# Issuing two weight casts in the context mixers instead of in tile 3's forward slot

## The diff under test

Two casts from DRAM to DRAM, each reading 2 MB of f32 and writing 1 MB of bf16, are issued by GpSimd at steps 8 and 12 of the context mixers, and no longer at steps 22 and 24 of tile 3's slot.

```diff
             for s in range(34):
                 if s < 8:
                     rp(8 + s % 2, s // 2)
+                if s in (8, 12):
+                    ahead("mod", 14 + s // 4)
                 if s == 17:
                     q.wait_ge(*ve.by("car", 9, 7, 1))
                     send(stf_d[:, :], STF[:].rearrange("p a b -> p (a b)"), "stf")
...
             for t in range(3, 8):
                 for s in range(30):
-                    if t == 3 and s in (22, 24):
-                        ahead("mod", 16 + (s - 22) // 2)
                     if t == 7 and s in (27, 28):
                         cast("gu2", s - 27)
```

## The computation

```python
m = (silu(cond) @ w_mod + b_mod).reshape(cond.shape[0], 9, 1, 1024)
sh1, sc1, g1, sh2, sc2, g2, sh3, sc3, g3 = (m[:, i] for i in range(9))
x = x + 0.5 * g1 * swiglu(modulate(x, norm1, sh1, sc1), ff1_gate, ff1_up, ff1_down)
y, hf, hb = mixer(modulate(x, norm2, sh2, sc2), h0_f, h0_b, p)
x = x + g2 * y
x = x + 0.5 * g3 * swiglu(modulate(x, norm3, sh3, sc3), ff2_gate, ff2_up, ff2_down)
y = rms_norm(x, norm_f)
```

## The kernel as it stood

| what | value |
|---|---|
| time, median of 3 runs | 3828.59 us (3819.74 to 4402.91) |
| time of the profiled execution | 3824.73 us |
| span of its slowest core (core 5) | 3823.2 us |
| spans of cores 0 to 7 | 3810.1, 3796.0, 3806.1, 3820.6, 3791.6, 3823.2, 3822.2, 3803.3 us |
| PE (TensorE) busy | 3676.3 us, 96% |
| DVE, ACT, POOL busy | 53%, 50%, 16% |
| chain that ended last | PE 82%, DVE 6%, DMA 6%, ACT 3%, issue 3% |
| PE idle for `WR<-s_wd`, whole span, core 5 | 21.2 us in 4 waits, longest 12.0 |
| the same from 1090 to 1215 us, cores 0 to 7 | 3.0, 2.5, 3.0, 6.6, 0, 3.9, 6.0, 0.6 us |
| PE idle from 680 to 880 us, core 5, longest | 5.7 us for ACT `MXCB` |

### One profiled run, no edit

The page is one execution under the profiler, slowest core; times in us unless marked ns, Lnnn a source line. Parts: engine busy times, 40 slices in busy tenths (PEclk is TensorE's granted clock), DMA queues, the critical chain, the costliest instruction groups (busy, mean ns, idle before and its releaser), DMA issues.

```text
span 3823.2 us, 54967 instructions; the slowest of 8 cores (3791.6 to 3823.2 us)
## 1 busy us (share of the span) xinstructions
PE 3676.3 (96%) x17769; PEld 1687.7 (44%) x17769; DVE 2034.4 (53%) x3131; ACT 1925.9 (50%) x2932; POOL 629.4 (16%) x649
## 2 busy tenths in 40 slices
PE   5999997999999999999999999999999999999999
PEld 2444433444444444444444444444444444444445
DVE  4443775777575666553644444544444453544532
ACT  4225675666566676664642535435263453535431
POOL 1220342311232122110011011110101111011010
PEclk9999998999999999999999999999999999999999
DMA  9978767756788756778566555455564555546443
GB/s 306 318 241 222 190 172 184 195 181 177 242 231 264 229 187 228 225 204 210 130 205 217 200 183 202 168 196 189 196 210 157 201 187 187 204 167 222 164 162 128
DMA packets 130791, 772.07 MB, mean 202 GB/s; under 512 B 15728, under 2 KB 18960, under 8 KB 69776
## 3 DMA queue, kind: packets, MB, share of 16 engines
q1 hardware_dynamic: 90560, 629.84, 49.0%
q0 software_dynamic: 22672, 107.25, 12.4%
q10 hardware_dynamic: 17280, 31.46, 2.7%
HBM read 683.27 MB, written 141.58 MB: 216 GB/s over the span
## 4 chain that ended last, share of the span: by engine, by line
PE 82%; DVE 6%; DMA 6%; ACT 3%; issue 3%; POOL 0%; DVEq 0%; SPq 0%; ACTq 0%; POOLq 0%
PE PS L424 32%; PE PS L376 28%; PE PS L463 18%; PE PS L563 3%; DMA WR<-s_wd 1%; PE PS L472 1%; ACT L816 1%; DMA STG<-w_mod 1%; DMA STQ<-w_gu 1%; DVE ZTI L1474 1%; DMA WR<-w_gu 1%; DMA FWX<-s_wx 1%; DMA XG<-XA 1%; DMA WR<-w_wg 0%; DVE H L1315 0%
## 5 line engine op out<-in xcount | busy, mean ns | idle before, releaser
L424 PE MATMUL PS<-XM,WR 128*128 128x512 bf16 x5248 | 1168.0, 381 | 16.7 <-DMA WR<-w_gu 3.9
L424 PEld LDWEIGHTS PS<-XM,WR 128*128 128x128 bf16 x5248 | 513.9, 98 | 643.5 <-issue 33.4
L463 PE MATMUL PS<-H,WR 128*128 128x512 bf16 x3344 | 739.5, 382 | 24.3 <-DMA WR<-s_wd 21.2
L816 ACT ACTIVATE TMP<-PS 128x512 f32<-128x512 f32 x640 | 378.7, 598 | 748.0 <-PE PS L424 381.2
L1315 DVE TENSOR_TENSOR H<-TMP,PS 128x512 bf16<-128x512 f32 x440 | 298.8, 685 | 689.2 <-PE PS L424 348.1
L376 PE MATMUL PS<-HM,WR 128*128 128x512 bf16 x2304 | 531.2, 379 | 3.1 <-DMA WR<-w_wg 2.7
L1970 POOL TENSOR_TENSOR RS<-RS,SQT 128x512 f32<-128x512 f32 x228 | 319.5, 1402 | 1223.0 <-ACT SQT L816 1174.1
L463 PEld LDWEIGHTS PS<-H,WR 128*128 128x128 bf16 x3344 | 328.7, 98 | 427.1 <-issue 39.7
L816 ACT ACT_TABLE_LOAD x267 | 342.6, 1283 | 111.4 <-PE PS L376 42.6
L1324 DVE SCALAR_TENSOR_TENSOR XG<-PS,GH,XG 128x512 f32<-128x512 f32 (+1 forms) x232 | 168.7, 731 | 346.6 <-PE PS L463 244.5
L376 PEld LDWEIGHTS PS<-HM,WR 128*128 128x128 bf16 x2304 | 223.3, 98 | 264.3 <-issue 3.7
(11 more groups left out here) (217 smaller groups left out, 3771.2 us busy)
## 6 DMA issues: line engine op xcount, KB each, us to landing
WR<-s_gu SPq DMA_DIRECT2D x176, 1024.0 KB, 6.5
WR<-s_wd SPq DMA_DIRECT2D x128, 704.0 KB, 5.0
WR<-s_f SPq DMA_DIRECT2D x68, 1024.0 KB, 5.9
STQ<-w_gu SPq DMA_DIRECT2D x22, 1024.0 KB, 14.8
XG<-XA SPq DMA_DIRECT2D x10, 2048.0 KB, 10.8
WR<-s_wv SPq DMA_DIRECT2D x18, 1024.0 KB, 6.7
WR<-s_wu SPq DMA_DIRECT2D x18, 1024.0 KB, 6.0
yout<-XG SPq DMA_DIRECT2D x9, 2048.0 KB, 12.1
```

The costliest lines, as they stand in the source:

```text
L424: ins = e.matmul(b, lhsT=v[:, a, kc, jj * 128:(jj + 1) * 128], rhs=xm[:, kc, :], start=kc == 0, stop=kc == 7)
L463: ins = e.matmul(b, lhsT=p[:, j * 128:(j + 1) * 128], rhs=h[:, j, :], start=j == 0, stop=j == NJ - 1)
L816: e.activation(out=out, in_=in_, func=func, **kw).then_inc(*ac.did(*key))
```

## Forecast, written ahead of the run

TensorE, busy 96% of the span, was taken to set the time. 5.7 us gained less 1 us gave 4.7 on core 5; 4 us off 3824.73 us, staying near the median, led to 3822 us, 8 times in 10 within 3811 to 3833.

## Measured

About level: a run takes 0.28% more time than it did.

The change made the kernel slower, by more than the measurement is uncertain: the median is 3834.37 us against 3823.46 us for the kernel before in the same session, a ratio of 1.0028 with a 95% interval of 1.0017 to 1.0039, about 11 us. (Now and then one or both groups of four cores run at a lower granted clock, whatever the kernel; those executions, from 3880 us up, are left out of every ratio here but not out of the medians, and without them the two medians are 3833.54 and 3822.89 us.) The profiled execution took 3832.76 us; its slowest core is core 7.

The account below looks back on a forecast made before the run.

Parts of the forecast that it names:

- What bounds the kernel, and the gain: Tile 3's down projection: TensorE's 3.9 us wait for a load and 1.8 us of low clock go, 5.7 us on core 5.
- When the casts go out: Context mixers: both casts go out nearly together, around 808 us, since GpSimd's list holds nothing between them.
- the 6 MB of traffic fills a hole: Context mixers, 820 to 840 us: DMA engines are 27% busy, so the casts' traffic fits while TensorE stays fully busy.
- 1 us charged for late landings: Context mixers: loads of f1 pieces and two stores ahead of the gate mixing may land some microseconds late, charged 1 us.
- The other side: Mixers' step 10: VectorE waits for two stores delayed up to 18.1 us, TensorE at 850 us; 10 us net loss, 3835 us.
- The sum: Whole kernel: 5.7 - 1 = 4.7 us saved on core 5, about the same on the other two long cores, less elsewhere.

## Afterwards

### Why the prediction was wrong

**The main cause.** The change took 3834.37 us against 3823.46 us before, 0.28% slower, because the two casts, issued at 809 us, run beside two stores of the buffers `YG` and `ZB` to DRAM. The gating writes its results over these buffers, and VectorE wants them at about 821 and 822 us, but must wait for the stores to land. The stores (1 MB each, issued at 803 to 804 us) landed after 23.0 and 31.4 us on core 7, where they took 9.3 and 11.3 us in the kernel before; the second of them was late on all eight cores, 25.7 to 33.4 us, the first on two. VectorE stood 5.1 and 7.5 us before the gating's first two results (for the second store it waited on every core, 6.8 to 14.5 us, and before the change on none), TensorE stood 3.5 and 8.4 us behind it on core 7 (6.3 to 14.0 us for the longer wait on the other cores), and 16 matmuls right behind took 6.12 us instead of 3.47, 2.6 us more, with a granted clock of 0.57. With the same two casts issued behind the landings of these stores, and nothing else different, VectorE waited for neither store on any core, and the stretch from SyncE's last load ahead of the gating to the store of the final states took 42.7 us again on the median core, as in the kernel before; with the change it takes 56.9. This rests on the traces: the times of whole runs of that kernel spread too much to tell it from the change.

**What bounds the kernel, and the gain: right.** The prediction said that a moved DMA counts only where TensorE waits for a landing, and that the cast at 1142.7 us in tile 3's slot holds a down-projection load, at a price of 5.7 us on core 5. In the kernel after no core waits there for such a piece, and on core 7 none of the seven loads issued from 1115.7 to 1159.1 us takes over 5.9 us. With both casts left out, the kernel was 6.3 us earlier behind tile 3's slot on the median core, and 5.2 us at its end. The term has the right size.

**When the casts go out: right.** Both go out together, at 808.8 and 809.4 us, where 808 was forecast, since GpSimd's list holds nothing that separates the two steps.

**The step that failed: "the 6 MB of traffic fills a hole", with 1 us charged for late landings.** The prediction put the casts' 6 MB into the stretch from 820 to 840 us, where the DMA engines were 27% busy. The charge was 1 us; the stretch of the mixers named above took 14.2 us longer on the median core. The mean over a stretch misled: the hole begins behind 819 us, and the casts start at 809. In stretches of 5 us the kernel before shows it (core 5; the last two columns are DMA share and GB/s):

```profile
809.00:814.00 5.00, 5.00 (x25) 2.29 (x24) 3.73 (x9) 3.25 (x6) 0.00 (x0) 1.00 1.01 422
814.00:819.00 5.00, 4.57 (x31) 2.30 (x28) 2.95 (x7) 2.46 (x4) 0.00 (x0) 1.00 1.01 420
819.00:824.00 5.00, 4.41 (x28) 2.14 (x26) 4.55 (x8) 1.38 (x3) 0.00 (x0) 1.00 0.37 140
```

The casts came into ten microseconds in which the DMA engines had nothing free, and what counts is the slack of each transfer in flight then. The store of `ZB` had about 8 us of slack (landed at 814.5 us, wanted at 822.4), less than one landing of a cast, which was 16.4 and 18.1 us in tile 3's slot; the prediction itself counted with 18.1 in its case for a slower time. The store already under way doesn't go first: in the kernel after it landed only at 835.6 us, behind both casts (15.2 and 24.4 us from issue, so near 834 us for the last), 31.4 us for 1 MB. The Trainium skill, DMA: Bandwidth & Descriptors, section "Queues, rings and completion order", says that each DMA engine takes turns between the queues that have work for it, a packet at a time. The trace agrees in so far as being first gave no precedence: the stores of SyncE's queue, issued 5 us ahead of the casts, landed at 826.7 and 835.6 us, the later of them behind both casts. It doesn't show the single turns.

**The other side, named but taken too lightly.** The strongest way to a slower time was written down: VectorE's mixing waits for the two stores, TensorE waits behind it, 3835 us. The time came out within 1 us of that, but the agreement is in part luck, since the delay reached TensorE in another place than was written: not at its wait for the scans' input, which kept its 5.7 to 5.8 us on all eight cores, but 20 us earlier, at the gating's matmuls. Not this mechanism was missed but its likelihood: its condition, a slack smaller than the casts' landing, could be read from the same trace and was not.

**The sum.** 5.7 us of gain less 1 us gave 4.7 for the long cores. On the median core the terms measured are 6.3 us of gain, 14.2 us of loss in the mixers and another 2.7 us lost up to the end of tile 3's slot, which makes 10.6 us slower there; the 2.7 us stand beside a new wait of TensorE for `FXC`, 2.0 to 3.1 us on every core, and were not explained (with the casts behind the stores five cores have it too). At the end of the span 8.2 us are left, and where the other 2.4 went was not looked into. The time, set by the slowest core, is 11 us longer. With casts in both places the kernel is 18 us slower, ratio 1.0048 (1.0037 to 1.0060), so in the time the two losses about add up; on the median core the sum would be 13.4 us, and 10.1 were measured.

**What stays open.** Whether the casts behind the stores beat the kernel before can't be said: the two ratios are 1.0012 (0.9989 to 1.0036) and 1.0020 (0.9991 to 1.0049), and late loads of `MWX`, the mixers' weights, then kept TensorE waiting up to 9.7 us; behind tile 3's slot that kernel was 3.5 and 6.6 us later than one without the casts, on the median core. Nor is it shown how the stores would have fared beside 6 MB of plain copies instead of casts.

### What to carry to other kernels

Before a bulk transfer is moved into a stretch where the DMA engines look idle, list the transfers that are in flight at the moment of its issue, and set for each its landing against the first instruction that waits for it; a transfer with less slack than the newcomer's landing time may show. Here one of two such stores did on all eight cores, and the other, issued 0.5 us earlier, on two. Stores count as much as loads, when a buffer is reused behind them. A step number in the list of an engine that waits for nothing is no time: to place a transfer behind others, let its issue wait for their landing.

### What the runs showed of the hardware that was not expected

- The busy share of the DMA engines says little of what they move. From 800 to 820 us they were 83% busy on core 5 before and 85% on core 7 after, with 313 and then 168 GB/s. What is new in the stretch is the casts, which read f32 from DRAM and write bf16 to DRAM. The GB/s of the profile hold only the bytes that they write, 2.10 MB for both, and the share isn't bounded beside them: on core 7 it is 1.38 from 809 to 814 us. By queue, from 800 to 860 us on core 7 of the kernel after (packets, MB, share of the engines' time; the casts are on q0, SyncE's loads and stores on q1):

```profile
q1 hardware_dynamic: 890, 6.50, 30.3%
q0 software_dynamic: 96, 2.10, 26.6%
```

So a megabyte written by a cast took 2.7 times the packet time of one moved on SyncE's queue, with the two running beside each other.

- A transfer under way for 5 us isn't protected from one that starts later on another queue. The 1 MB store went from 11.3 to 31.4 us (cores 5 and 7), and with a single cast beside it (2 MB read, 1 MB written) it took up to 24.8 us.
- 11.9 us of waiting, in two pieces of 3.5 and 8.4, cost TensorE another 2.6 us through the clock: behind the wait 16 matmuls took 6.12 us at a granted clock of 0.57, and 3.47 us once it was back at 1.00.
